# Attention logits: the bounds-and-forget pass of two units as four products on quarters of the array's rows

### What does this kernel compute?

```python
# logit[t,s] = q_t.k_s / sqrt(d) + F_t - F_s   (s <= t),  F = cumsum log f
s = jnp.einsum('bhqd,bkhd->bhqk', q_blk, k_all)
s = s + fq_blk.transpose(0, 2, 1)[..., None] - f_k[:, :, None, :]
s = jnp.where((kpos[None, :] <= qpos[:, None])[None, None], s, -jnp.inf)
p = jax.nn.softmax(s, axis=-1)
return jnp.einsum('bhqk,bkhd->bqhd', p, v_all)
```

### What does the change do?

The fourth pass moves in front of the other three and is done for both units of a pair at once: the rows that hold bounds and forget sums are kept twice, at the start of every 32-row quarter, and the four products (two heads, two units) go to four quarters of the array's rows and four PSUM banks. The tiles are cleared and loaded accordingly, with twice as many small DMAs and row fills; the other three passes are as they were.

```diff
--- before.py
+++ after.py
@@ -1949,6 +1949,8 @@
         page = [sb(f"page{w}", [P, g.D]) for w in range(2)]
         table = sb("table", [1, g.NS * PG], I32)
         half = [slice(0, HD), slice(HD, P)]
+        QUARTER = HD // 2
+        quarter = lambda a, x: slice(a * HD + x * QUARTER, a * HD + (x + 1) * QUARTER)
         cleared = sem("cleared")
         rows_loaded, f_loaded = sem("rows_loaded"), sem("f_loaded")
         v_loaded = [sem(f"v_loaded{u}") for u in range(2)]
@@ -2016,7 +2018,7 @@
         def more_clears(u):
 
             return [(more[b][u][:, :].bitcast(F32), 0.0) for b in range(2)] + \
-                   [(more[b][u][rows_, :].bitcast(F32), 1.0) for b in range(2) for rows_ in (slice(0, 4), slice(HD, HD + 4))]
+                   [(more[b][u][rows_, :].bitcast(F32), 1.0) for b in range(2) for rows_ in (slice(at, at + 4) for at in range(0, P, QUARTER))]
         clears = [(ones[:, :], 1.0), (zero[:, :], 0.0)]
         clears += [(pick[:, :], 0.0)] + [(pick[P // 4 * b:P // 4 * b + 1, b:b + 1], 1.0) for b in range(4)]
         clears += more_clears(0)
@@ -2037,8 +2039,10 @@
 
                 def load_f(j, u):
                     for a in range(2):
-                        sp.dma_start(more[1][u][a * HD + 2:a * HD + 4, :].bitcast(F32),
-                                     g.f_both[ds(4 * (2 * j + u) + 2 * a, 2), :]).then_inc(f_loaded, 16)
+                        for x in range(2):
+                            at = a * HD + x * QUARTER
+                            sp.dma_start(more[1][u][at + 2:at + 4, :].bitcast(F32),
+                                         g.f_both[ds(4 * (2 * j + u) + 2 * a, 2), :]).then_inc(f_loaded, 16)
 
                 def load_f_wide(j, u, c):
                     sp.dma_start(f_wide[:, :, c * NB:(c + 1) * NB],
@@ -2054,7 +2058,7 @@
                         return
                     sp.wait_ge(turn_used, base + n + 1 + 1)
                     for a in range(2):
-                        for row, src in ((0, m_hi), (1, m_lo)):
+                        for row, src in ((0, m_hi), (1, m_lo), (QUARTER, m_hi), (QUARTER + 1, m_lo)):
                             at = a * HD + row
                             sp.dma_start(more[0][u][at:at + 1, G * NB:(G + 1) * NB].bitcast(F32)
                                          .rearrange("a (r c) -> a r c", c=P), src[a * R:(a + 1) * R, :].bitcast(F32))\
@@ -2189,20 +2193,28 @@
                     h = 2 * j + u
                     G, i = exp_units[e]
                     if e == 0:
-                        pe.wait_ge(f_loaded, 32 * h + 32)
+                        pe.wait_ge(f_loaded, 64 * h + 64)
                     if i == 0:
-                        pe.wait_ge(m_stored, 64 * (NG * h + G) + 64 + 64)
+                        pe.wait_ge(m_stored, 128 * (NG * h + G) + 128 + 128)
                     pe.wait_ge(p_ready, UN * h + e + 2)
+
+                def bounds(j, u, units):
+                    for s in units:
+                        G, i = exp_units[s]
+                        skip = max(0, i - R * G) * P
+                        keys, queries = slice(i * P, (i + 1) * P), slice(G * NB + skip, (G + 1) * NB)
+                        for a in range(2):
+                            pe.matmul(bank(bank_st[s % 2] + a)[:, skip:NB], more[1][u][quarter(a, s % 2), keys],
+                                      more[0][u][quarter(a, s % 2), queries], start=i < R * G, stop=False, skip_group_check=True)
 
                 def logits(j, u, e):
                     G, i = exp_units[e]
                     skip = max(0, i - R * G) * P
                     keys, queries, cols = slice(i * P, (i + 1) * P), slice(G * NB + skip, (G + 1) * NB), slice(skip, NB)
                     b = bank_st[e % 2]
-                    two_heads(b, cols, hi[1][u], hi[0][u], keys, queries, i < R * G, False)
+                    two_heads(b, cols, hi[1][u], hi[0][u], keys, queries, False, False)
                     two_heads(b, cols, hi[1][u], lo[0][u], keys, queries, False, False)
-                    two_heads(b, cols, lo[1][u], hi[0][u], keys, queries, False, False)
-                    two_heads(b, cols, more[1][u], more[0][u], keys, queries, False, True).then_inc(st_full, 1)
+                    two_heads(b, cols, lo[1][u], hi[0][u], keys, queries, False, True).then_inc(st_full, 1)
 
                 def weigh_v(j, u, e):
                     h = 2 * j + u
@@ -2253,6 +2265,7 @@
                         if i >= R * G:
                             masks(bank_st[s % 2], (i - R * G) * P, g.hide_kq)
                     max_unit(j, u, e)
+                    bounds(j, u, (e, e + 1))
                     logits(j, u, e)
                     logits(j, u, e + 1)
                     max_unit(j, u, e + 1)
@@ -2369,7 +2382,7 @@
                     if kind == "m_row":
                         G = a
                         dve.wait_ge(turn_full, base + n + 1)
-                        dve.wait_ge(m_stored, 64 * (NG * h + G) + 64)
+                        dve.wait_ge(m_stored, 128 * (NG * h + G) + 128)
                         src = turn_at(n)[0:2 * R, 0:P]
                         dve.tensor_scalar(m_hi[:, :], src, -1.0, None, ALU.mult).then_inc(m_chain, 1)
                         dve.wait_ge(m_chain, NG * h + G + 1)
@@ -2426,7 +2439,7 @@
                 dve.sem_inc(turn_used, 1)
                 dve.sem_inc(max_done, 1)
                 dve.sem_inc(m_ready, 1)
-                dve.sem_inc(m_stored, 64)
+                dve.sem_inc(m_stored, 128)
                 dve.sem_inc(page_done, 2)
                 for s in range(2):
                     dve.sem_inc(o_stored[s], 16)
```

### What did one profiled run look like?

The page is one execution under the profiler, slowest core; times in us unless marked ns, Lnnn a source line. Parts: engine busy times, 40 slices in busy tenths (PEclk is TensorE's granted clock), DMA queues, the critical chain, the costliest instruction groups (busy, mean ns, idle before and its releaser), DMA issues. The chain is left out here.

```text
span 3042.1 us, 41097 instructions
## 1 busy us (share of the span) xinstructions
PE 2825.1 (93%) x15688; PEld 2012.3 (66%) x15688; DVE 1442.7 (47%) x3473; ACT 1002.0 (33%) x1628; POOL 713.0 (23%) x413
## 2 busy tenths in 40 slices
PE   5899999996999978999999999699999999994998
PEld 3677677775778856778777777355555555552667
DVE  3523232014777627432362125666666666643433
ACT  4413232113555646210242111144444444442000
POOL 0000000000000000000000000487888788884000
PEclk8999999997999988999999999599999999996999
DMA  7124433313675524211423311513431343115673
GB/s 245 70 69 140 137 137 123 125 52 139 195 225 188 162 92 178 77 73 40 155 106 73 72 50 51 150 55 109 118 82 51 109 117 82 53 36 178 222 215 117
DMA packets 286172, 355.04 MB, mean 117 GB/s; under 512 B 44279, under 2 KB 176695, under 8 KB 285944
## 3 DMA queue, kind: packets, MB, share of 16 engines
q1 hardware_dynamic: 283680, 344.14, 36.0%
q0 software_dynamic: 2304, 8.39, 0.8%
HBM read 250.12 MB, written 102.10 MB: 116 GB/s over the span
## 5 line engine op out<-in xcount | busy, mean ns | idle before, releaser
L2464 POOL TENSOR_TENSOR at_p_sum<-at_p_sum,at_p 128x1024 f32<-128x1024 f32 (+3 forms) x264 | 521.5, 1975 | 84.6 <-ACT at_p L2310 61.3
L2310 ACT ACTIVATE at_p<-psum 128x1024 f32<-128x1024 f32 (+1 forms) x320 | 270.2, 895 | 383.4 <-PE psum L2137 363.8
L2361 DVE CUSTOM_DVE_ANT_0 psum<-psum,at_f_wide 128x512 f32<-128x512 f32 (+3 forms) x640 | 377.0, 631 | 0.0
L895 PE MATMUL psum<-kv_w_hi,kv_h_hi 128*128 128x512 f32 x768 | 301.3, 392 | 10.9 <-DVE kv_w_lo L1072 10.9
L896 PE MATMUL psum<-kv_w_lo,kv_h_hi 128*128 128x512 f32 x768 | 299.8, 390 | 0.0
L897 PE MATMUL psum<-kv_w_hi,kv_h_lo 128*128 128x512 f32 x768 | 299.5, 390 | 0.0
L2217 PE MATMUL psum<-at_p,at_v 128*64 128x512 f32 (+3 forms) x1280 | 270.4, 543 | 0.7 <-ACT at_p L2310 0.7
L1193 POOL MEMSET kv_f_hi<- 128x352 f32 x1 | 0.4, 391 | 1068.3 <-POOLq L2848 1068.3
L895 PE MATMUL psum<-gla_w_hi,gla_h_hi 128*128 128x512 f32 x512 | 202.5, 396 | 8.0 <-DVE gla_w_lo L1072 8.0
L897 PE MATMUL psum<-gla_w_hi,gla_h_lo 128*128 128x512 f32 x512 | 202.9, 396 | 0.0
L896 PE MATMUL psum<-gla_w_lo,gla_h_hi 128*128 128x512 f32 x512 | 202.6, 396 | 0.0
(11 more groups left out here) (412 smaller groups left out, 5736.2 us busy)
## 6 DMA issues: line engine op xcount, KB each, us to landing
gla_w_raw<-in_ada_w SPq DMA_DIRECT2D x8, 2048.0 KB, 8.8
kv_h_lo<-x1T SPq DMA_DIRECT2D x8, 2048.0 KB, 9.3
at_f_wide<-F SPq DMA_DIRECT2D x32, 512.0 KB, 5.2
at_page<-in_cache_k SPq DMA_DIRECT2D x32, 512.0 KB, 3.6
gla_w_raw<-in_gla_w_in SPq DMA_DIRECT2D x6, 2048.0 KB, 8.0
mod_w<-in_ada_w SPq DMA_DIRECT2D x4, 2048.0 KB, 13.3
mod_x<-in_x_prompt SPq DMA_DIRECT2D x16, 512.0 KB, 5.3
v_gla<-gla_stage SPq DMA_DIRECT2D x32, 256.0 KB, 2.0
```

The lines of the kernel that those rows point to most:

```text
L895: pe.matmul(out, left[0], right[0], start=first, stop=False)
L2310: act.activation(p_tile[e % PT][:, :, skip:NB], pair_of(bank_st[e % 2])[:, :, skip:NB], ACT.Exp)\
L2361: op = dve.tensor_tensor_reduce(pair_of(at(n))[:, a, 0:w], pair_of(at(n))[:, a, 0:w], f_wide[:, a, c * NB:c * NB + w], 1.0, -3.0e38, ALU.s ...
L2464: pool.tensor_tensor(p_sum[s][:, :, skip:NB], p_sum[s][:, :, skip:NB], p_tile[e % PT][:, :, skip:NB], ALU.add).then_inc(p_added, 1)
```

### How fast was the old version?

| what | value |
|---|---|
| time, median of 3 | 3045.44 us (3045.05 to 3046.53) |
| the profiled execution's own time | 3043.72 us |
| its span in the profile | 3042.1 us |
| TensorE busy | 2825.1 us (93%) |
| VectorE busy | 1442.7 us (47%) |
| ScalarE busy | 1002.0 us (33%) |
| GpSimd busy | 713.0 us (23%) |
| granted TensorE clock, mean | 0.962 |

### Did it help?

New time over old: 1.0079, so slower.

The kernel became slower: 3065.73 us (3062.82 to 3070.04, 4 runs) against 3045.24 us before (3039.92 to 3046.53, 4 runs). The ratio is 1.0079, with a 95% interval from 1.0066 to 1.0092, some 24 us; the two medians by themselves differ by 20.5 us.

The account below looks back on a forecast made before the run. TensorE was taken as the attention's limit, 96.74 of 100 us busy. Saved passes gave 2.1 us per head pair, 16.7 us over eight; less 3 us for GpSimd, 14 us faster: 3031.5 us, range 3021 to 3044.

Parts of the forecast that it names:

- one ordinary slot in the row of passes: Attention on TensorE: four quarter products share one 512-column slot, so two full units cost one pass less, 0.23 us.
- the four products run together: Attention on TensorE: four products on quarters of the rows run at once, as two products on halves do.
- The strongest counter-case of the prediction: Quarter products don't run together, four weight loads unhidden: 0.1 us more on each of 160 pairs, 3061 us; slower 0.09.
- The gain by the slot: One pass fewer per pair of units on TensorE: 2.1 us per head pair, 16.7 us over eight head pairs.
- the discount: 3 us taken off the gain for GpSimd, which has 18% left, for longer clearing and doubled small DMAs.
- VectorE's first maximum cuts the gain: Between a pair's two maxima only some 0.11 us is spare before TensorE waits for VectorE's 512-wide first maximum.
- the prediction's sum: Per head pair: seven full pairs gain 0.11 us, five 0.23, one mixed diagonal pair 0.17, others nothing: 2.1 us.

### Why was the prediction wrong?

The prediction was 14 us faster, 3031.5 us; the kernel took 3065.73 us, 24 us by the ratio more than before.

**The main cause, and the step that failed: the change between halves and quarters of the array's rows was put at nothing, and it costs TensorE more than the saved pass gives.** The prediction let the four quarter products take one ordinary slot in the row of passes, 0.23 us. In the trace after, the quarters start 0.43 us behind the halves before them, the next halves 0.43 us behind the quarters, and the pass after that 0.34 us behind those. From the first maximum to the second logits pass that is 1.20 us, against 0.80 us in a run where the same place holds one pass on halves: 0.40 us more, for a saved pass of 0.23 us. The Trainium skill states a rule that bears on it in "TensorEngine Tiling (Array Packing)", section "Tiling Modes", key properties: changing the tiling mode, and not merely the tile, drains the TensorE. The trace agrees that a change costs time; whether that time is the drain or the weight load that now starts together with its own product, no run here parts.

The trace of the kernel before held a sign of it. Products on all 128 rows that follow a maximum on halves start 0.43 us behind it, where halves follow at 0.34 us, and their weight load is late in the same way:

```profile
2208.01 0.50 PE L2137 MATMUL psum<-at_kT_hi,at_qT_hi 64*128 64x512 f32 x2
...
2208.44 0.42 PEld L2146 LDWEIGHTS psum<-ident,at_k_rows 128*128 128x128 f32 x4 [0.25 <-issue]
2208.44 0.66 PE L2146 MATMUL psum<-ident,at_k_rows 128*128 128x128 f32 x4
```

**In microseconds.** With the quarters alone, and the small DMAs as before, the kernel was 17 us slower than before (ratio 1.0057); with one pass on halves in the same place, also with the DMAs of before, 17 us faster (0.9945). The two runs have the same number of pass slots, so cutting the rows in quarters and back costs about 34 us. Their traces put it somewhat lower: from the first to the last product with v it is 808.0 us with quarters and 779.6 us with halves, 28 us. The mean from first to second maximum over 88 full pairs of each trace is 2.49 and 2.17 us. The last pair of a block pays nothing, since it waits for VectorE anyway.

**That the four products run together was right.** The trace shows four in 0.50 us, and where the quarter pass was issued twice in a row the second added 0.23 us. The strongest counter-case of the prediction, quarters that don't run together and loads that are no longer hidden, gave 3061 us, near the measured time, but that is luck: the quarters do run together, and the loads are exposed by the change of cut and not by their number.

**The gain by the slot, 16.7 us before the discount, was right within the scatter of the runs.** One pass on halves fewer per pair, at no other cost, measured 17 us in a kernel that leaves out the second unit's bounds (ratio 0.9945; 3025.62 against 3043.23 us), with 12 to 22 us inside the interval. So was the reading that VectorE's first maximum cuts the gain: in full pairs the mean between the maxima fell from 2.34 to 2.17 us, 0.17 us for a pass of 0.23, and the prediction's sum has 0.16 us on the average of such a pair.

**The doubled small DMAs were mis-sized.** The prediction took 3 us off for GpSimd, clearing and small DMAs together. With the moves alone (the doubled DMAs and the longer clearing, products as before) the kernel was 15 us slower (3054.77 against 3041.07, ratio 1.0051). The cause is one wait: eight issues of row fills, some 0.6 us each, stand on the queue ahead of the store of the attention's output where four stood before, VectorE waits for that store to reuse its tile, and TensorE waits for VectorE (8.6 us in the profiled run). With a second output tile the same kernel took 3042.95 us against 3043.23, ratio 1.000. The longer clearing, which stayed in that run, costs nothing that can be measured. The executions with the moves alone spread from 3050 to 3060 us, more than the wait in the trace of the shortest explains; the two longest also have the lowest mean granted clocks, 0.961 and 0.960 against 0.964, and which of the two brings the other is not shown.

**The sum.** The change as a whole is at plus 24 us and the quarters alone at plus 17, so the moves add about 7 us in it. The traces say the same: from the first to the last product with v the change takes 22.3 us more than before and the quarters alone 15.3 us, and the 7.0 us between them are as long as TensorE's wait for the output tile in the change. That the moves cost less there than the 15 us by themselves may come from the slower TensorE, which leaves the store more time. One comparison points that way: with the faster pass on halves the same moves cost 12 us (0.9986 with them, 0.9945 without), and TensorE waited 9.5 us for the tile. It was not tested by itself.

### What carries over to other kernels?

Count changes of the array's cut, not only passes, and weigh one saved pass (0.23 us here) against two changes (0.40 us together). Products of one cut behind each other pay the change only once; the quarter pass issued twice showed that, but no run here gathered the passes of several pairs. Look in the trace before for a neighbour that already makes such a change, and take its price from there. Before adding even small DMAs to a queue, look for what stands behind them: a store whose tile is needed again soon turns eight issues of 0.6 us into waits of two other engines, and a second tile takes the whole cost away. An experiment that puts an ordinary pass in the place of a clever one shows whether the idea or its form failed.

### What did the runs show of the hardware?

Quarter products by themselves ran at full pace: a second pass of four products, 32 rows by 512 columns each, added 0.23 us, as long as a pass of two products on 64 rows.

A change of cut between 64 and 32 rows, at 512 columns, cost about 0.20 us in all, half of it in front of the first pass of the new cut and half in front of the next one. With 0.23 us from pass to pass without a change, the first pass of the new cut came at 0.33 us when the pass before it was not the first of its own cut (the halves behind a second quarter pass) and at 0.43 us when it was (the quarters behind a maximum, the halves behind a single quarter pass). The second pass of a cut came at 0.34 us, of quarters and of halves alike, and from there on it was 0.23 us.

In the profile it shows as no idle time of PE: the passes themselves are listed longer (0.50 instead of 0.40 us) and TensorE's busy share stays at 97%. What gives it away is the number of instructions per window (702 against 720), the start times, and the weight loads, which are listed with 0.24 us of idle time before them and start together with their own products.
